# Segment sums of the own chunk: one fp32 tile and two fp32 products a group in place of two rounded halves and four rounded products

## What was changed

`sr` and `DA` become one fp32 tile each. `masked` makes one product per direction instead of two, and `own_decays` one fp32 product per direction instead of two rounded ones. The rounded copy of the masks (`ends`) falls away, and `masks` are read directly. The values of the segment sums are the same up to rounding.

```diff
-        DT, EA = (sb(n, [P, 2, SH]) for n in ("DT", "EA"))
-        DA = [sb(n, [P, 2, SH], F32R) for n in ("DAH", "DAL")]
-        ends = sb("ends", [P, 2, P], F32R)
+        DT, EA, DA = (sb(n, [P, 2, SH]) for n in ("DT", "EA", "DA"))
...
-        sr = [sb(n, [P, 2, R * P], F32R) for n in ("srH", "srL")]
+        sr = sb("sr", [P, 2, R * P])
...
-                for part in range(2):
-                    for d in range(2):
-                        ins = pe.matmul(ps[:, 7], ends[:, d], sr[part][:, d], start=part == d == 0, stop=part == d == 1)
+                for d, end in enumerate((SLOW, SUP)):
+                    ins = pe.matmul(ps[:, 7], masks[:, end], sr[:, d], start=d == 0, stop=d == 1)
                 ins.then_inc(seg_mm, 1)
...
-                for d, end in enumerate((SLOW, SUP)):
-                    dve.tensor_copy(ends[:, d], masks[:, end])
...
-                step(dve.tensor_copy(DA[0][:], four(dA)[:, OWN]))
-                split(dve, DA[1][:], four(dA)[:, OWN], DA[0][:]).then_inc(dve_ok, 1)
+                dve.tensor_copy(DA[:], four(dA)[:, OWN]).then_inc(dve_ok, 1)
...
-                for part in range(2):
-                    for d in range(2):
-                        ins = pool.tensor_tensor(per_head(sr[part][:, d]), bcast(DA[part][:, d, g * R:(g + 1) * R].unsqueeze(2), R, P),
-                                                 bcast(masks[:, (UP, LOW)[d]].unsqueeze(1), R, P), ALU.mult)
+                for d in range(2):
+                    ins = pool.tensor_tensor(per_head(sr[:, d]), bcast(DA[:, d, g * R:(g + 1) * R].unsqueeze(2), R, P),
+                                             bcast(masks[:, (UP, LOW)[d]].unsqueeze(1), R, P), ALU.mult)
                 ins.then_inc(sr_ok, 1)
```

## The computation

```python
a_cum = jnp.cumsum(dtc * a.astype(f32).reshape(g, r), axis=2)
seg = a_cum[:, :, :, None] - a_cum[:, :, None, :]
decay = jnp.exp(jnp.where(lower, seg, -jnp.inf))
cb = jnp.einsum('bcign,bcjgn->bcijg', cc, bc)
y_diag = jnp.einsum('bcijgr,bcjgrp->bcigrp', cb[..., None] * decay, dtx)
```

## The kernel as it stood

| | us |
|---|---|
| time, median of 3 | 1081.15 (1076.68 to 1084.42) |
| span of the profiled execution, slowest core (core 6) | 1080.5 |
| spans of the eight cores | 1038.9 to 1080.5 |
| PE busy | 973.3 (90%) |
| DVE busy | 714.6 (66%) |
| POOL busy | 571.3 (53%) |
| ACT busy | 490.4 (45%) |

### Profiler output for the unedited kernel

One profiled execution on the slowest core, in us unless ns is written; L12 is line 12 of the kernel. 1 busy time (PEld: TensorE's weight loads), 2 busy tenths in 40 slices (PEclk: granted clock), 3 DMA queues, 4 the chain that ended last, 5 costly groups with the idle time before them and its releaser, 6 DMA issues.

```text
span 1080.5 us, 13079 instructions; the slowest of 8 cores (1038.9 to 1080.5 us)
## 1 busy us (share of the span) xinstructions
PE 973.3 (90%) x4988; PEld 794.7 (74%) x4988; DVE 714.6 (66%) x638; ACT 490.4 (45%) x799; POOL 571.3 (53%) x525
## 2 busy tenths in 40 slices
PE   5969999899999998999999899899998868878886
PEld 1368887797887977879778695688887746656665
DVE  0397954754636736547186466856666688989897
ACT  1444652330433314314134036667677576456663
POOL 0143337456346473463555628634344297768795
PEclk9989999888888897888889978788899999889999
DMA  8913211120111200201112002164434688767991
GB/s 256 310 40 89 58 59 41 39 78 20 57 41 39 69 29 20 78 20 59 40 39 78 1 11 90 59 195 133 141 99 125 217 281 311 245 234 254 307 292 50
DMA packets 34814, 124.45 MB, mean 115 GB/s; under 512 B 5440, under 2 KB 5568, under 8 KB 33472
## 3 DMA queue, kind: packets, MB, share of 16 engines
q1 hardware_dynamic: 32304, 119.61, 34.3%
q10 hardware_dynamic: 2448, 4.00, 1.2%
HBM read 123.07 MB, written 0.52 MB: 114 GB/s over the span
## 4 chain that ended last, share of the span: by engine, by line
PE 50%; DVE 23%; POOL 11%; DMA 5%; ACT 5%; issue 5%; SPq 0%; ACTq 0%; DVEq 0%; POOLq 0%
PE ps_ssd L587 24%; DVE wt L111 9%; PE ps_e L1980 3%; POOL srL L1153 3%; PE ps_a L1424 3%; PE ps_ssd L641 3%; PE ps_ssd L655 3%; POOL srH L1153 2%; PE ps_a L1381 2%; PE ps_a L1436 2%; DVE hT L305 2%; DMA xt<-in_ctx 2%; PE ps_ssd L609 2%; POOL xw L1133 2%; POOL wsL L111 2%
## 5 line engine op out<-in xcount | busy, mean ns | idle before, releaser
L587 PE MATMUL ps_ssd<-hTH,wsH 128*128 128x512 f32 (+1 forms) x576 | 224.8, 390 | 0.0
L587 PE MATMUL ps_ssd<-hTL,wsH 128*128 128x512 f32 (+1 forms) x576 | 216.7, 376 | 0.0
L587 PE MATMUL ps_ssd<-hTH,wsL 128*128 128x512 f32 (+1 forms) x576 | 216.6, 376 | 0.0
L998 DVE TENSOR_SCALAR cv<-pre,conv 128x1280 f32<-128x1280 f32 x24 | 65.4, 2724 | 198.1 <-POOL pre L1115 198.1
L1000 DVE SCALAR_TENSOR_TENSOR cv<-pre,conv,cv 128x1280 f32<-128x1280 f32 x96 | 171.5, 1786 | 3.4
L587 PEld LDWEIGHTS ps_ssd<-hTH,wsH 128*128 128x128 f32 x576 | 120.0, 208 | 17.7 <-issue 1.9
L587 PEld LDWEIGHTS ps_ssd<-hTH,wsL 128*128 128x128 f32 x576 | 119.9, 208 | 17.7 <-issue 1.9
L587 PEld LDWEIGHTS ps_ssd<-hTL,wsH 128*128 128x128 f32 x576 | 119.3, 207 | 16.6
L111 POOL TENSOR_TENSOR wsL<-raw_s,wsH 128x1024 fp32r<-128x1024 f32 x41 | 103.0, 2520 | 51.7 <-ACT wsH L740 51.7
L1133 POOL TENSOR_TENSOR xw<-tk,W 128x256 f32<-128x256 f32 x112 | 70.5, 659 | 64.9 <-PE ps_ssd L655 64.9
L111 POOL TENSOR_TENSOR wt<-tail_raw,wt 128x1024 fp32r<-128x1024 f32 x27 | 83.3, 3102 | 24.5 <-ACT wt L2072 24.5
(11 more groups left out here) (283 smaller groups left out, 2069.2 us busy)
## 6 DMA issues: line engine op xcount, KB each, us to landing
tail_raw<-in_w_tail SPq DMA_DIRECT2D x58, 512.0 KB, 5.7
raw_more<-in_w_tail SPq DMA_DIRECT2D x48, 512.0 KB, 6.3
raw_s<-in_w_front SPq DMA_DIRECT2D x44, 512.0 KB, 3.6
late<-in_w_late SPq DMA_DIRECT2D x32, 512.0 KB, 4.4
wm<-in_w_mod SPq DMA_DIRECT2D x8, 1024.0 KB, 10.6
xt<-in_x SPq DMA_DIRECT2D x8, 512.0 KB, 12.8
wc<-in_w_c SPq DMA_DIRECT2D x8, 512.0 KB, 4.8
raw_more<-in_w_tail ACTq DMA_DIRECT2D x6, 512.0 KB, 6.1
```

The costliest lines, as they stand in the source:

```text
L587: ins = pe.matmul(o[:, 0:width], wp[a][:, kk], h[b][:, kk, tok:tok + width], start=kk == 0 and (a, b) == PARTS[0], stop=kk == KD - 1 and ( ...
L998: step(dve.tensor_scalar(out, tap_at(0), cw[:, 0:1], cw[:, TAPS:TAPS + 1], ALU.mult, ALU.add))
```

## Measured

The edit saved 3.4% of the run time.

The changed kernel took 1050.31 us in the median of four runs (1042.32 to 1089.87), the kernel before 1078.91 (1071.62 to 1084.42). In two of the four runs the cores of one die ran over 1% longer at a lower granted clock (1055.15 and 1089.87 us); without such runs the ratio is 0.966, with a 95% interval of 0.960 to 0.972. On another chip it was 0.959 (0.953 to 0.965).

A forecast was written before the change was run, and what follows sets the result against it. TensorE was taken to bound the kernel in the mixer's eight groups, its one sizeable wait there being for GpSimd. Removing 15.8 us of waits and adding 7.5 us of dearer products, about -8 us, gave 1073 us from 1081.15, range 1064 to 1083.

The forecast's parts named there:

- The wait would go: Mixer's eight groups: dropping two of four decay products ends GpSimd's last about 4 us sooner, removing all 15.8 us of TensorE's waits.
- Two fp32 products cost 0.8 to 1.05 us more than four rounded ones: TensorE's sums in each mixer group: two fp32 products cost 2.1 us, adding 0.8 to 1.05 a group, some 7.5 over eight.
- -15.8 + 7.5: Whole kernel: TensorE's waits for GpSimd removed, dearer fp32 products added, about -8 us, so 1081.15 becomes 1073.
- a price on other cores: Cores with little wait for GpSimd: at a lower granted clock two fp32 products take near 3.3 us.
- The strongest case named against the forecast: Cores with little wait collect nothing and pay dearer products; slowest core ends at 1088 us; slower by over 1%: chance 0.08.

## Afterwards

### Why the prediction was wrong

The forecast was 1073 us, most likely no change beyond 1%; the kernel became 3.4% faster (2.7% by the medians of all runs).

**The main cause.** GpSimd makes two masked products a group instead of four, so TensorE no longer idles 3.3 us for them, and the clock, which fell to half after six of seven such gaps on the core followed here, stays up. The measure is the mixer stretch, the time from the first to the last start of the mixer's stream products, on cores that were never granted 0.81 in it: 513.3 and 513.5 us before, 495.6 to 496.9 with the change. With GpSimd making four products again and TensorE keeping the two fp32 sums, all of it was given back (512.4 to 515.7 us). The clock's own share shows in the kernel before with its gap filled by ten products of no use: 505.3 to 506.4 us, with GpSimd as slow as ever. A second, smaller part belongs to the fp32 sums: with GpSimd's two products and four rounded sums the stretch was 500.0 to 502.8 us, so 10.5 to 13.3 us came from GpSimd's part alone and the other 3 to 7 only with fp32 sums beside it.

**The wait would go: right, but not the whole of it stayed gone.** All of the 15.8 us of waiting for GpSimd on the slowest core went (23.1 on core 3, which had no 0.81 stretch in the mixer). But on the slowest core of the changed kernel 9.2 us of another wait stood in their place, which the forecast did not have. The convolution's chain, which starts from the same GpSimd work, was close behind. In the changed kernel's chain of waits on core 3 one group reads (start, length, what):

```profile
378.26 0.18 POOL pre L1104
...
379.27 3.01 DVE cv L992
382.28 0.02 issue
382.30 2.22 DVE cv L994
384.52 0.02 issue
384.55 2.22 DVE cv L994
386.77 0.02 issue
386.79 1.56 DVE cv L994
388.36 0.02 issue
388.38 1.56 DVE cv L994
389.94 0.02 issue
389.97 1.28 ACT cv L766
391.25 0.04 issue
391.29 1.09 PE ps_ssd L639 x8
```

So what releases TensorE now is the halos, then five taps on VectorE and the activation. That wait rose from 3.0 to 15.0 us, so on core 3 11.1 us were saved and not 23.1.

**Two fp32 products cost 0.8 to 1.05 us more than four rounded ones: right in size.** Measured were 1.88 us against 1.09 at full clock, 0.79 more. The rows it was worked out from (24 rounded products in 6.30 us, four in 1.34) ran at a granted 0.81, which the forecast did not say. What was wrong is that this makes the kernel slower: with four rounded sums in their place, all else as in the change, the stretch was 500.0 to 502.8 us, against 495.6 to 496.9 with the fp32 sums.

**The step that failed is the sum, "-15.8 + 7.5": it has no term for the clock that comes back.** The lower clock stood in the forecast only as a price on other cores, though the rows already had a sign of it: the same four products took 1.34 us in one group, at a granted 0.81, and 2.07 in another, at 0.50 right behind a gap. For core 3 the account closes within 1 us: the two waits 15.0 - 26.1 = -11.1; fp32 sums in the seven groups that the stretch holds 7 x 0.79 = +5.5; half-clock stretches from 27.3 to 3.4 us, of which half is lost (stream products start 0.43 us apart in them and 0.23 at full clock), -12.0; together -17.6, measured 496.6 - 513.3 = -16.7. Without the clock it would be -5.6. It was tried on the other kernels too:

| what ran, on core 3 | waits | products | clock | together | measured |
|---|---|---|---|---|---|
| GpSimd makes two, four rounded sums | -5.5 | 0 | -8.6 | -14.1 | -13.3 |
| the same and three useless products | -10.5 | +4.9 | -6.8 | -12.4 | -11.8 |
| GpSimd makes four, two fp32 sums | -1.1 | +5.5 | -6.8 | -2.4 | -0.8 |
| the kernel before, gap filled | -13.9 | +16.1 | -12.0 | -9.8 | -7.1 |

Each useless product took about 0.23 us at full clock (three 0.70 us, ten 2.3). All rows but the last agree within 2 us; for the filled gap 2.7 us are not accounted for, and every sum is somewhat too hopeful. The Trainium skill, "TensorE: Matmul & The Clock Gate", section "HAM oscillation — how this bites in real kernels", describes this: a wait lets the clock down, and the next work starts at half rate. The trace agrees: in the kernel before, the 5 us behind the gap at 457 us of core 3 were granted 0.50.

**The slowest core gained more than that.** Its time went from 538.8 + 541.7 (mixer stretch and the rest) to 511.8 + 531.9. Of the 27.0 us in the mixer, 16.7 are what core 3 gained, which had no 0.81 stretch there; the other 10 go with time at a granted clock of 0.81, of which the slowest core had more before. Windows of the kernel before, core 6:

```profile
195.00:199.00 4.00, 1.55 (x8) 1.35 (x9) 3.80 (x3) 0.22 (x1) 2.40 (x2) 0.99 0.00 0
199.00:202.00 3.00, 3.00 (x13) 2.48 (x12) 0.33 (x1) 3.00 (x5) 0.63 (x4) 0.50 0.00 0
202.00:206.00 4.00, 4.00 (x19) 3.25 (x18) 3.54 (x2) 3.95 (x6) 2.75 (x4) 0.96 0.11 11
206.00:210.00 4.00, 4.00 (x18) 3.32 (x17) 3.93 (x3) 0.43 (x1) 0.00 (x0) 0.84 0.33 124
210.00:350.00 140.00, 136.67 (x656) 114.95 (x654) 76.12 (x56) 44.45 (x74) 73.28 (x100) 0.81 0.14 45
350.00:368.00 18.00, 18.00 (x112) 16.83 (x111) 12.46 (x11) 5.36 (x9) 5.67 (x11) 0.81 0.15 54
368.00:380.00 12.00, 11.95 (x57) 9.68 (x57) 9.97 (x10) 4.91 (x9) 7.01 (x6) 1.00 0.36 105
```

TensorE idles, then goes at half clock, then about 4 us at full, and then 162 us at 0.81. The same comes again at about 410 us. By the trace's record of the clock, 12 of the 14 such stretches that began in the mixer before, on six of eight cores, began 4 to 8 us after a half-clock stretch had ended. In each of the three profiled executions of the changed kernel there was one on two cores in the mixer, all begun before the first group's decays; with the gap filled there was none. One of them costs a core about 15 us (510.6 to 511.9 against 495.6 to 496.9).

That the gaps bring these stretches on is a guess, and the runs speak for it only in part. On one chip 30 of 56 core times of the kernel before had a mean clock under 0.90, and none of 32 with the change (lowest 0.919). On another it was 40 of 56 before, 6 of 32 with the change and 10 of 48 with the gap filled, but also only 12 of 48 with the gaps kept and fp32 sums on TensorE. And the changed kernel had an execution of 1089.87 us with four cores at 0.83 to 0.88. So these 10 us may in part be luck. The 9.8 us beyond the mixer have no changed code behind them: the rest took 525.6 to 541.7 us over the cores before, 528.2 to 545.6 after.

The strongest case named against the forecast, 1088 us on cores with little wait, did not come up.

**Open.** It stays open why fp32 sums keep the clock up where rounded products of the same duration, with nearly the same wait behind them, don't. The length of the gap alone isn't shown to be it (1.92 and 1.84 us), and with gaps of 3.3 us the fp32 sums went with fewer half-clock stretches as well (four to five instead of seven).

### What to carry to other kernels

A wait of TensorE that returns in every group is to be priced with the clock behind it: read the granted clock in windows of a few us around it, and add half of each half-clock stretch to the wait. Then look for the chain that is next behind the one removed; here it took back 12 of 23 us. And a cheaper instruction ahead of a wait on the engine that sets the pace may buy only a longer wait and a lower clock (2.6 us instead of 1.8 here, and three to five half-clock stretches instead of at most one), so measure it with its neighbour, not alone.

### What was not expected of the hardware

- A gap of 3.3 us every 66 us put the resumption at half clock in six of seven groups. Gaps of 1.9 us still did so in two or three of seven groups when rounded products stood ahead, and gaps of 1.8 us in none, on 18 cores, when fp32 products did.
- In the mixer the 0.81 level mostly came in stretches of about 162 us and by pairs of cores: before, cores 0, 1, 6 and 7 together at about 205 and 418 us, while cores 2 and 3, of the same die as 0 and 1, never had it in that execution. The Trainium skill, "TensorE: Matmul & The Clock Gate", section "Seeing it yourself", tells of a peak-current limit at 13/16 of the clock that takes the whole die while the load lasts. The level agrees (0.81); that a whole die is taken does not, and the measurement decides here.
- Chips differ: the kernel before took 1082 us on two of them and 1059.9 on another, where no core's mean clock was under 0.92.
- In the chain above, the two of VectorE's taps that began while GpSimd made the masked products (381.55 to 385.42 us) took 2.22 us each, and the same taps took 1.56 us once it had finished.
